# Query projections of a latent mixer in three passes of high and low parts

## What was changed

The query blocks use `product3` on parts: the latents' parts are made by VectorE while they are turned (the query's turned latents alternate between two PSUM banks), and the weights' parts by GpSimd, two pairs ahead of mixer A's merge on that engine and four behind it. The parts take space in which the output weights lay, so those are loaded when the final pair's last query block is done.

```diff
+            b_cq_hi, b_cq_lo = part(..., 3, TOK) ...
+            b_wq_hi, b_wq_lo = ([part(f"b_wq_{k}{i}", 3, 256) for i in range(2)] for k in ("hi", "lo"))
 # MixerB.blocks
-                q = [product(cols(0, HALF), lambda c, h=h: wq[:, c, h * P:(h + 1) * P],
-                             lambda c, s=s: self.cq[:, c, s:s + HALF], 3) for h in (0, 1) for s in halves]
+                wq = lambda c, h: tuple(w[i % 2][:, c, h * P:(h + 1) * P] for w in (b_wq_hi, b_wq_lo))
+                cq = lambda c, s: tuple(a[:, c, s:s + HALF] for a in (b_cq_hi, b_cq_lo))
+                q = [product3(cols(0, HALF), lambda c, h=h: wq(c, h), lambda c, s=s: cq(c, s), 3) for h in (0, 1) for s in halves]
...
+            def sp_last_q(self, sp):
+                sp.wait_ge(self.proj.ready, after(8 * (B_PAIRS - 1) + 7))
+            def split_pair(self, pool, i):
+                pool.wait_ge(self.pair_in[i % 2], 32 * (i // 2) + 32)
+                if i > 1:
+                    pool.wait_ge(self.proj.ready, after(8 * (i - 2) + 7))
+                pool.tensor_copy(b_wq_hi[i % 2][:], self.wq[i % 2]).then_inc(self.chain, 1)
+                pool.wait_ge(self.chain, 3 + i)
+                pool.tensor_tensor(b_wq_lo[i % 2][:], self.wq[i % 2], b_wq_hi[i % 2][:].bitcast(F32), ALU.subtract
+                                   ).then_inc(self.wq_lo_made, 1)
 # MixerB.pe: the latents turned, then the first blocks
-                        pe.wait_ge((self.turned_q, self.turned_kv)[part], after(t - 1))
+                        pe.wait_ge((self.turned_q, self.turned_kv)[part], after(t - 2 + part))
+                        bank = (self.q_bank(t), proj_ps[:, 1])[part]
...
-                self.proj.pe(pe, self.blocks(0), 0)
+                self.proj.pe_one(pe, self.blocks(0), 0, 0)
+                pe.wait_ge(self.wq_lo_made, 1)
+                self.proj.pe(pe, self.blocks(0), 0, first=1)
...
+            def q_bank(self, t):
+                return (pT_ps if t % 2 else proj_ps)[:, 0]
 # MixerB.pe_pair, ahead of block n of the next pair
+                        if n == 1:
+                            pe.wait_ge(self.wq_lo_made, i + 2)
 # MixerB.dve
-                    dve.tensor_tensor(self.cq[:, :, t * P:(t + 1) * P], proj_ps[:, 0, 0:QR]..., gq..., ALU.mult).then_inc(self.turned_q, 1)
+                    dve.tensor_tensor(b_cq_hi[:, :, at], bank[:, 0:QR]..., gq..., ALU.mult).then_inc(self.cq_hi_made, 1)
...
+                    dve.wait_ge(self.cq_hi_made, t + 1)
+                    for c in range(3):
+                        last = dve.scalar_tensor_tensor(b_cq_lo[:, c, at], bank[:, c * P:(c + 1) * P], gq[:, c:c + 1],
+                                                        b_cq_hi[:, c, at].bitcast(F32), ALU.mult, ALU.subtract)
+                    last.then_inc(self.turned_q, 1)
 # SyncE, phase b
-  [mix_b.sp_early, mix_a.join_sp, mids[0].sp_weights, mix_b.sp]
+  [mix_b.sp_early, mix_a.join_sp, mix_b.sp, mix_b.sp_last_q, mids[0].sp_weights]
 # GpSimd, phase b
-  [mix_a.merge_pool]
+  [mix_b.pool_first_pairs, mix_a.merge_pool, mix_b.pool_other_pairs]
```

More of the change, by code:

```diff
@@ L59 @@
 C_PARTS_AT = 11392
+B_CQ_AT = 5376
 TAIL_AT = 29440
@@ L218, in program @@
             assert TAIL_AT + 2 * D + 2 * TOK < ARENA
+        with ExitStack() as shared:
+            shared.enter_context(nc.sbuf_tensor("below_b_q", [P, NT * D + 2 * DC * TOK + B_CQ_AT], F32))
+            b_cq_hi = part("b_cq_hi", 3, TOK)
+            shared.enter_context(nc.sbuf_tensor("below_b_parts", [P, ARENA - DC * D - B_CQ_AT - 3 * TOK], F32))
+            b_cq_lo = part("b_cq_lo", 3, TOK)
+            b_wq_hi, b_wq_lo = ([part(f"b_wq_{k}{i}", 3, 256) for i in range(2)] for k in ("hi", "lo"))
         x = sb("x", [P, NT, D])
@@ L1160, in __init__ @@
                 self.junk = Carve(c.at - QR)(QR)
-                assert c.at == 5376
-                self.cq = c(3, TOK)
+                assert c.at == B_CQ_AT
+                c(3, TOK)
                 self.ckv = c(2, TOK)
@@ L1189, in __init__ @@
                 self.turned_q = slots("b_turned_q")
+                self.cq_hi_made = sem("b_cq_hi_made")
+                self.wq_lo_made = sem("b_wq_lo_made")
                 self.turned_kv = slots("b_turned_kv")
@@ L1208, in blocks @@
             def blocks(self, i):
-                halves, wq, wkv = (0, HALF), self.wq[i % 2], self.wkv[i % 2]
-                q = [product(cols(0, HALF), lambda c, h=h: wq[:, c, h * P:(h + 1) * P],
-                             lambda c, s=s: self.cq[:, c, s:s + HALF], 3) for h in (0, 1) for s in halves]
+                halves, wkv = (0, HALF), self.wkv[i % 2]
+                wq = lambda c, h: tuple(w[i % 2][:, c, h * P:(h + 1) * P] for w in (b_wq_hi, b_wq_lo))
+                cq = lambda c, s: tuple(a[:, c, s:s + HALF] for a in (b_cq_hi, b_cq_lo))
+                q = [product3(cols(0, HALF), lambda c, h=h: wq(c, h), lambda c, s=s: cq(c, s), 3) for h in (0, 1) for s in halves]
                 k = [product(cols(0, HALF), lambda c: wkv[:, c, 0:P], lambda c, s=s: self.ckv[:, c, s:s + HALF], 2) for s in halves]
@@ L1246, in sp, with pool_first_pairs, pool_other_pairs @@
                     self.load_pair(sp, i)
+            def sp_last_q(self, sp):
[8 more added lines that the diff above has]
+                                   ).then_inc(self.wq_lo_made, 1)
+            def pool_first_pairs(self, pool):
+                for i in range(2):
+                    self.split_pair(pool, i)
+            def pool_other_pairs(self, pool):
+                for i in range(2, B_PAIRS):
+                    self.split_pair(pool, i)
             def latent_pe(self, pe):
@@ L1320, in pe @@
                         for i, s in enumerate(srcs):
-                            last = pe.transpose(proj_ps[:, part, i * P:(i + 1) * P], s, ident[:])
+                            last = pe.transpose(bank[:, i * P:(i + 1) * P], s, ident[:])
                         last.then_inc(self.turned, 1)
@@ L1371, in dve @@
                 for t in range(NT):
+                    at, bank = slice(t * P, (t + 1) * P), self.q_bank(t)
                     dve.wait_ge(self.turned, after(2 * t))
-                    dve.tensor_tensor(self.cq[:, :, t * P:(t + 1) * P], proj_ps[:, 0, 0:QR].rearrange("p (c t) -> p c t", c=3),
-                                      gq.unsqueeze(2).to_broadcast([P, 3, P]), ALU.mult).then_inc(self.turned_q, 1)
+                    dve.tensor_tensor(b_cq_hi[:, :, at], bank[:, 0:QR].rearrange("p (c t) -> p c t", c=3),
+                                      gq.unsqueeze(2).to_broadcast([P, 3, P]), ALU.mult).then_inc(self.cq_hi_made, 1)
                     dve.wait_ge(self.turned, after(2 * t + 1))
-                    dve.tensor_tensor(self.ckv[:, :, t * P:(t + 1) * P], proj_ps[:, 1, 0:KVR].rearrange("p (c t) -> p c t", c=2),
+                    dve.tensor_tensor(self.ckv[:, :, at], proj_ps[:, 1, 0:KVR].rearrange("p (c t) -> p c t", c=2),
                                       gkv.unsqueeze(2).to_broadcast([P, 2, P]), ALU.mult).then_inc(self.turned_kv, 1)
+                    dve.wait_ge(self.cq_hi_made, t + 1)
[3 more added lines that the diff above has]
+                    last.then_inc(self.turned_q, 1)
                 mix_a.weigh_dve(dve)
@@ L2506, in a_stores_landed @@
                 mix_a.stored(sp, sum(mix_a.tiles(g) for g in range(GROUPS)))
-            run(sp, {"mix0": [load_x], "a": [mix_a.sp, a_stores_landed], "b": [mix_b.sp_early, mix_a.join_sp, mids[0].sp_weights, mix_b.sp],
+            run(sp, {"mix0": [load_x], "a": [mix_a.sp, a_stores_landed], "b": [mix_b.sp_early, mix_a.join_sp, mix_b.sp, mix_b.sp_last_q, mids[0].sp_weights],
                      "mid0": [mids[0].sp], "moe0": [tails[0].sp_numbers, experts.sp(0), tails[0].sp_first],
@@ L2532, in _ @@
         def _(pool):
-            run(pool, {"mix0": [mix_a.pool_first], "a": [mix_a.pool_zero, mix_a.pool_slabs, mix_b.latent_pool], "b": [mix_a.merge_pool],
+            run(pool, {"mix0": [mix_a.pool_first], "a": [mix_a.pool_zero, mix_a.pool_slabs, mix_b.latent_pool], "b": [mix_b.pool_first_pairs, mix_a.merge_pool, mix_b.pool_other_pairs],
                        "moe0": [experts.pool(0)], "c": [mix_c.pool],
```

## What the kernel has to compute

```python
def mixer_b(u, g_qa, w_qb, g_kva, w_kvb):
    c_q, c_kv, k_r = jnp.split(u, [384, 640], axis=-1)
    q = (rms_norm(c_q, g_qa) @ w_qb).reshape(Bn, S, 12, 64 + 32)      # 384 -> 12 heads of 96
    kv = (rms_norm(c_kv, g_kva) @ w_kvb).reshape(Bn, S, 12, 64 + 64)
    ...                      # rotary part, softmax(q k^T) v per head
mix = jnp.concatenate([a, b], axis=-1) @ w_out_even
```

## The kernel as it stood

| | |
|---|---|
| median of 3 runs (lowest, highest) | 2320.68 us (2320.05, 2325.48) |
| profiled execution: its own time, its span | 2320.74 us, 2318.9 us |
| busy over the span: PE, DVE, ACT, POOL | 93%, 64%, 55%, 15% |
| phase b, latents turned | 331.2 to 341.0 us |
| first pair's blocks, then six pairs | 341.0 to about 544.5 us |
| output weights, 4 MB: issue to landing | 15.6 us (median of two) |
| GpSimd subtraction into fp32r, 128x512, in layer 1 | 1,274 ns (mean of two) |

### Profiler output for the unedited kernel

How to read it: one execution, slowest core, us unless ns; L and a number is a source line. 1 busy time by engine, 2 the same in 40 slices (tenths; PEclk the granted TensorE clock), 3 DMA queues, 4 the chain that set the end, 5 groups by cost and what they waited for, 6 DMA issues and landing times. The chain is left out here.

```text
span 2318.9 us, 32685 instructions
## 1 busy us (share of the span) xinstructions
PE 2157.4 (93%) x11688; PEld 1640.7 (71%) x11688; DVE 1487.6 (64%) x2064; ACT 1273.7 (55%) x1618; POOL 354.9 (15%) x264
## 2 busy tenths in 40 slices
PE   4999989999969999999997999998969999999997
PEld 3888876666847777777765888886856777777774
DVE  4122035555578889889874445445487888888986
ACT  4233144445257777777754335335336777777774
POOL 1312223000001221221204001100000221221210
PEclk9999989999979999999998999999979999999998
DMA  4311131000299999999981011011159999999993
GB/s 134 88 51 51 37 126 56 24 1 28 95 371 395 382 387 392 382 386 391 382 301 50 26 44 61 26 31 73 64 219 404 384 389 391 382 386 391 383 390 136
DMA packets 139605, 503.90 MB, mean 217 GB/s; under 512 B 14935, under 2 KB 23511, under 8 KB 136196
## 3 DMA queue, kind: packets, MB, share of 16 engines
q1 hardware_dynamic: 132292, 477.39, 53.5%
q0 software_dynamic: 6944, 24.38, 4.6%
q10 hardware_dynamic: 288, 1.05, 0.1%
HBM read 472.77 MB, written 31.52 MB: 217 GB/s over the span
## 5 line engine op out<-in xcount | busy, mean ns | idle before, releaser
L2054 DVE TENSOR_TENSOR w_lo<-arena,w_hi_more 128x2048 fp32r<-128x2048 f32 x192 | 431.2, 2286 | 121.5 <-ACT w_hi_more L2050 121.5
L2054 DVE TENSOR_TENSOR w_lo<-arena,w_hi 128x2048 fp32r<-128x2048 f32 x192 | 432.8, 2282 | 22.1 <-ACT w_hi L2050 19.8
L2050 ACT ACTIVATE w_hi<-arena 128x2048 fp32r<-128x2048 f32 x192 | 356.0, 1905 | 21.5 <-PE proj_ps L2068 12.8
L2050 ACT ACTIVATE w_hi_more<-arena 128x2048 fp32r<-128x2048 f32 x192 | 356.4, 1903 | 3.8 <-DMA arena<-w_up 3.2
L746 ACT ACTIVATE arena<-proj_ps 128x512 f32<-128x512 f32 (+6 forms) x78 | 40.0, 513 | 234.1 <-PE proj_ps L732 218.7
L2068 PE MATMUL proj_ps<-w_lo,x_hi 128*96 128x512 f32 x512 | 161.8, 397 | 0.0
L2068 PE MATMUL pT_ps<-w_lo,h_hi 128*96 128x512 f32 x512 | 161.1, 395 | 0.0
L2068 PE MATMUL score_ps<-w_lo,x_hi 128*96 128x512 f32 x512 | 159.7, 393 | 0.0
L657 ACT ACTIVATE arena<-pT_ps 128x512 f32<-128x512 f32 (+3 forms) x140 | 74.8, 535 | 146.3 <-PE pT_ps L592 145.7
L748 DVE COPY arena<-proj_ps 128x256 f32<-128x256 f32 (+6 forms) x44 | 22.5, 511 | 178.7 <-PE proj_ps L732 174.5
L2271 POOL COPY moe_scatter_idx<-idxT 96x1 uint32 (+1 forms) x30 | 5.4, 180 | 812.5 <-ACT arena L2147 812.5
(11 more groups left out here) (250 smaller groups left out, 4858.7 us busy)
## 6 DMA issues: line engine op xcount, KB each, us to landing
arena<-w_gate SPq DMA_DIRECT2D x128, 1024.0 KB, 8.5
arena<-w_up SPq DMA_DIRECT2D x128, 1024.0 KB, 8.2
arena<-w_down SPq DMA_DIRECT2D x128, 1024.0 KB, 6.8
aT<-w_a SPq DMA_DIRECT2D x12, 1024.0 KB, 5.0
arena<-w_c SPq DMA_DIRECT2D x12, 1024.0 KB, 4.8
arena<-w_out SPq DMA_DIRECT2D x2, 4096.0 KB, 15.6
residual_rows<-x SPq DMA_DIRECT2D x12, 512.0 KB, 2.6
arena<-residual_rows SPq DMA_DIRECT2D x6, 1024.0 KB, 7.2
```

The costliest lines, as they stand in the source:

```text
L2050: act.activation(self.hi(run, i), self.raw[:, slot], ACT.Copy).then_inc(self.w_hi, 1)
L2054: dve.tensor_tensor(self.lo(run, i), self.raw[:, self.raw_slot(run, i)], self.hi(run, i).bitcast(F32), ALU.subtract).then_inc(self.w_lo, 1)
```

## Measured

Change in run time: -0.38%.

The changed kernel takes 2312.80 us (median of 5 runs, 2311.28 to 2314.16) against 2321.89 us for the kernel before (5 runs). The ratio is 0.9962, with a 95% interval of 0.9951 to 0.9973: 6 to 11 us faster, about 9 us at the middle. The profiled execution took 2314.13 us, its span 2312.3 us.

A forecast was written before the change was run, and what follows sets the result against it. The prediction took TensorE to set the pace of the six head pairs (busy 28.81 of 29.00 us). It summed 2320.7 - 9.1 (shorter query blocks) + 0.7 (low parts) = 2312.3 us, range 2309 to 2317.5.

The forecast's parts named there:

- A block costs 1.56 us in nine passes instead of 1.94 in six, 0.38 us less; 24 blocks give 9.1 us: Latent mixer's six head pairs, TensorE: query blocks in high and low parts, priced from layer 1, take 9.1 us off.
- The attention's own chain has room: Pair stage: scores' way through maximum, exponential and scaling has over a microsecond to spare; steps shorten 0.38 us at most.
- The low parts fit into the turning of the latents, but for 0.5 to 1 us at the last tile: VectorE, six tiles: three more operations of 0.25 us fit the 1.55 us period; only the last tile adds 0.5 to 1 us.
- The output weights land in time: Last pair: the load needs 15.6 us and starts a whole pair's attention, about 28 us, ahead of its use.
- GpSimd's splits have about 28 us each: Pair stage: each split of query weights on GpSimd has a pair's length of some 28 us.
- The way to slower: splits of 3.7 us that end late, and TensorE waits: GpSimd's late splits make TensorE wait some 3.7 us in five pairs: 2330 us; slower by over 0.3% had chance 0.04.

## Looking back

### Why the prediction was right

The prediction was 2312.3 us, and 2312.8 us was measured. The main cause of the gain is that a query block of mixer B got shorter on TensorE (1.94 us in f32, 0.37 us less in passes of high and low parts), and TensorE sets the pace of that stage: 28.81 of 29.00 us busy before and after. With the query blocks put back to f32 and all else left as changed, the kernel took 2321.53 us, which is the time of before (2321.67 us in the same runs). That the forecast came within 0.5 us is partly luck: the five runs spread over 2.9 us, the sum started from 2320.7 us where five runs of the kernel before have a median of 2321.89 us, and the part behind mixer B differs from execution to execution by more than the error.

- *A block costs 1.56 us in nine passes instead of 1.94 in six, 0.38 us less; 24 blocks give 9.1 us.* Held. The step with a block went from 2.80 to 2.43 us, and a pair with its four blocks from 32.44 to 30.98 us. The 20 blocks inside pairs gave 7.25 us, 0.36 each. The first pair's four gave 1.71 us. By an estimate, 1.71 less 4 times 0.36, some 0.3 us of that go beyond the passes at full clock; that stretch began at half clock in both kernels (0.50, for about 4.9 us before and 4.6 us after). The 24 blocks together gave 8.96 us. The price came from a stage that already ran the same shape in the same three passes.
- *The attention's own chain has room.* Held as far as it was needed. With a third of the passes left out, a pair took 28.90 us with TensorE busy for 28.71 us of it, and a step with a block shrank from 2.80 to 1.91 us. So 0.89 us a step could be taken out; the "over a microsecond" of room that was forecast had no row behind it and isn't shown.
- *The low parts fit into the turning of the latents, but for 0.5 to 1 us at the last tile.* Held: 0.74 us more, though the working was loose. Added up, the durations named (0.56, 0.41 and three of 0.25 us, the last without a row) are 1.72 us, more than the tile's 1.55 us. They fit because each operation starts before the one ahead ends: 0.47, 0.34 and 0.77 us from start to start, 1.58 us a tile. It also needed the second PSUM bank. With the query's turned latents in one bank the stretch took 5.45 us more, in an execution at half clock throughout.
- *The output weights land in time.* Held: issued at 508.77 us, landed 13.4 us later, first read at 538.08 us. In the kernel before, moving this load alone left the time where it was (ratio 1.0003, 0.9993 to 1.0012).
- *GpSimd's splits have about 28 us each.* This step missed for pair 2 (the third). GpSimd first finishes mixer A's merge, so it began that pair's split at 382.62 us, 26 us after the weights had been asked for, and ended it at 385.48 us. TensorE's first use was at 390.92 us. The split had 8.3 us and not 28, of which 5.4 us were left over, and the time did not show it. The first two pairs' splits had no 28 us either: pair 1's weights landed by 345.26 us, its split ended at 348.00 us, and the first use was at 359.92 us. The step looked at each pair's length and not at what stands ahead of the split in GpSimd's order.
- *The way to slower: splits of 3.7 us that end late, and TensorE waits.* The split was over-priced. The subtraction took 1.81 us of its forecast 1.9 us, but the copy, priced like it, took 0.82 us: 2.6 us in all. In the trace no query block waits for GpSimd.

GpSimd's timeline in the changed kernel, at the narrowest place (pair 2), with the merge's last operation above:

```profile
381.67 0.72 POOL L1140 TENSOR_TENSOR arena<-arena 128x256 f32<-128x256 f32 x1
382.62 0.95 POOL L1266 CAST b_wq_hi<-arena 128x768 fp32r<-128x768 f32 x1 [0.23 <-POOL arena L1140]
383.65 1.83 POOL L1268 TENSOR_TENSOR b_wq_lo<-arena,b_wq_hi 128x768 fp32r<-128x768 f32 x1
```

The matmul records also show why three passes can beat one f32 product at all. An f32 matmul of 384 columns occupied TensorE for 1.94 / 3 = 0.65 us, an fp32r one for 0.17 us, so three of the latter are 0.52 us. The Trainium skill says in "FP8 and Floating Point Precision", section "TensorE Precision Notes", that true FP32 takes four passes, high and low parts in all four combinations. The trace comes near that, with a factor of 3.7 (0.65 to 0.17 us); the change leaves the low x low pass out.

What the changed kernel left open: the profiled executions differ by up to 4.5 us in the part behind mixer B, with or without the change, and none of these runs explains that.

### What to carry to other kernels

Where TensorE is full and another engine has time, an f32 product in three fp32r passes saved a fifth of its time here (0.37 of 1.94 us), and the price can be read from any stage that already does so. Make the parts on the engines that wait, and check two things ahead of time: that the reader and the next writer of a PSUM bank don't have to take turns (without one more bank this stretch took 5.45 us longer here), and what stands ahead of the new work in its engine's own order, not only how long a stage is.

### What the runs showed of the hardware

VectorE's scaling and GpSimd's subtraction can stand in each other's way. With only two passes in the query blocks, two scalings of 128x256 that take 0.62 us together elsewhere took 2.17 us. The first took 0.36 us. The second started at about 383.2 us, just behind the start (383.08 us) of a subtraction of GpSimd that ended at 384.98 us, and it ended 0.15 us behind that, at 385.13 us. The Trainium skill states in "SBUF — State Buffer", section "Who interferes with whom", that VectorE in a two-port mode, which a `tensor_scalar` can enter, and GpSimd contend for one shared pair of ports, and that whichever issues first has it for its whole instruction while the other is blocked. This occurrence agrees with it. In the changed kernel the scalings started only 0.5 us ahead of the subtraction's end, took 0.91 us together, and cost TensorE nothing: that pair took 30.97 us, the next one 30.98 us.

While the latents were turned, the granted clock differed between kernels whose work there was the same. In the kernel before, the transposes ran at half clock throughout (0.50, 1.2 GHz, from 330 to 344 us; five transposes in 1.33 us). In the kernel with only the load moved, the clock rose to full speed (1.00, 2.4 GHz) between 334 and 336 us, five transposes took 0.77 us, and phase b was 2.67 us shorter in that execution. TensorE had been busy alike in both just before, 1.71 of the 2 us from 332 to 334 (columns: span; PE, PEld, DVE, ACT, POOL; clock; DMA; the kernel before first, then the one with the load moved):

```profile
332.00:334.00 2.00, 1.71 (x8) 1.01 (x6) 1.17 (x3) 1.14 (x4) 0.00 (x0) 0.50 1.02 380
334.00:336.00 2.00, 1.55 (x7) 1.05 (x7) 1.34 (x4) 0.00 (x0) 0.00 (x0) 0.50 0.85 265
332.00:334.00 2.00, 1.71 (x8) 1.31 (x8) 0.89 (x2) 1.62 (x4) 0.00 (x0) 0.50 0.90 323
334.00:336.00 2.00, 1.53 (x10) 0.99 (x8) 1.19 (x3) 0.00 (x0) 0.00 (x0) 0.87 0.94 266
```

Ten timed runs of that kernel did not show such a gain (ratio 1.0003), and in the profiled execution the part behind phase b was 3.1 us longer than in that of the kernel before. Whether the load has a part in when the clock rises stays open.
